# The decays of q computed in half tiles among the projection fills, and every second scan state rescaled by ACT

**Trace summary.** How to read it: one execution, slowest core, us unless ns; L and a number is a source line. 1 busy time by engine, 2 the same in 40 slices (tenths; PEclk the granted TensorE clock), 3 DMA queues, 4 the chain that set the end, 5 groups by cost and what they waited for, 6 DMA issues and landing times.

```text
span 1315.8 us, 22713 instructions; the slowest of 8 cores (1311.5 to 1315.8 us)
## 1 busy us (share of the span) xinstructions
PE 1097.9 (83%) x8198; PEld 554.9 (42%) x8198; DVE 633.0 (48%) x1191; ACT 503.5 (38%) x705; POOL 421.8 (32%) x797
## 2 busy tenths in 40 slices
PE   1299949998879778888788877878789989999994
PEld 0144424443334344545353545444444434444441
DVE  4411101112758665868686777777646441111113
ACT  3311101112778745555464656464411251111111
POOL 5524362343211224142423333241422222332410
PEclk9599969999889788989898989989899989999997
DMA  9976994577252146060606152432479436463633
GB/s 199 158 96 88 131 137 68 83 126 136 38 74 33 9 61 81 14 87 18 87 16 85 25 77 33 67 45 44 65 117 196 65 40 88 64 87 45 73 38 128
DMA packets 116029, 102.76 MB, mean 78 GB/s; under 512 B 16208, under 2 KB 110672, under 8 KB 115920
## 3 DMA queue, kind: packets, MB, share of 16 engines
q0 software_dynamic: 100368, 79.94, 46.6%
q1 hardware_dynamic: 15552, 21.36, 5.0%
HBM read 168.57 MB, written 12.58 MB: 138 GB/s over the span
## 4 chain that ended last, share of the span: by engine, by line
PE 69%; DVE 10%; ACT 8%; issue 7%; DMA 4%; POOL 1%; SPq 1%; DVEq 0%; ACTq 0%; POOLq 0%
PE ps L383 23%; PE ps L422 12%; PE ps L548 9%; PE ps L451 4%; PE ps L369 2%; DMA t_ring<-w_gu 2%; DMA t_xT<-xT 2%; PE ps L742 2%; PE ps L751 2%; PE ps L585 2%; PE ps L582 2%; PE ps L622 2%; PE ps L614 1%; PE ps L586 1%; DVE t_arena L1246 1%
## 5 line engine op out<-in xcount | busy, mean ns | idle before, releaser
L383 PE MATMUL ps<-t_uT,t_ring 128*128 128x512 bf16 x1408 | 312.7, 385 | 16.1 <-DMA t_ring<-w_gu 11.4
L383 PEld LDWEIGHTS ps<-t_uT,t_ring 128*128 128x128 bf16 x1408 | 139.0, 99 | 188.3 <-issue 27.2
L548 PE MATMUL ps<-t_uT,t_ring 128*128 128x512 bf16 x736 | 182.4, 392 | 13.0 <-DVE t_scr L1194 10.3
L1084 DVE TENSOR_TENSOR t_arena<-t_scrb,ps 128x1024 bf16<-128x1024 bf16 x44 | 53.7, 1221 | 260.0 <-PE ps L383 243.1
L422 PE MATMUL ps<-t_arena,t_ring 128*128 128x512 bf16 x704 | 153.9, 379 | 0.0
L1427 POOL DMA_DIRECT2D t_ring<-w_gu x176 | 93.1, 604 | 168.2 <-PE ps L383 95.2
L818 ACT ACTIVATE t_scrb<-ps 128x1024 bf16<-128x1024 f32 x44 | 45.1, 1025 | 261.8 <-PE ps L383 261.8
L1451 POOL COPY t_arena<-t_cb 128x256 bf16<-128x256 bf16 x80 | 43.0, 566 | 282.2 <-PE ps L622 282.2
L786 ACT ACTIVATE t_scrb<-t_xT 128x512 bf16<-128x512 f32 x64 | 37.5, 624 | 212.8 <-PE ps L358 120.7
L1427 POOL DMA_DIRECT2D t_ring<-w_down x128 | 67.7, 569 | 125.2 <-PE ps L383 82.3
L1077 DVE SCALAR_TENSOR_TENSOR t_xT<-ps,t_modx,t_xT 128x512 f32<-128x512 f32 x48 | 36.1, 751 | 148.7 <-PE ps L422 131.3
(11 more groups left out here) (206 smaller groups left out, 1646.5 us busy)
## 6 DMA issues: line engine op xcount, KB each, us to landing
t_ring<-w_gu POOLq DMA_DIRECT2D x176, 128.0 KB, 6.5
t_ring<-w_ada POOLq DMA_DIRECT2D x144, 128.0 KB, 7.4
t_ring<-w_down POOLq DMA_DIRECT2D x128, 88.0 KB, 3.4
t_ring<-w_cxab POOLq DMA_DIRECT2D x64, 128.0 KB, 9.0
t_ring<-w_qkv POOLq DMA_DIRECT2D x48, 128.0 KB, 6.6
t_xT<-xT SPq DMA_DIRECT2D x8, 512.0 KB, 19.5
x_s<-t_xT SPq DMA_DIRECT2D x8, 512.0 KB, 4.2
t_ring<-w_zg POOLq DMA_DIRECT2D x64, 64.0 KB, 3.7
```

Source lines behind the costliest of these rows:

```text
L383: i = e.matmul(ps[:, half * 512:(half + 1) * 512], lhsT=r[:, o:o + 128], rhs=uT[:, c, half * 512:(half + 1) * 512], start=(c == 0), stop=( ...
L548: m_ = e.matmul(b, lhsT=r[:, part * 1024 + c * 128:part * 1024 + (c + 1) * 128], rhs=uT[:, c, cols], start=(c == 0), stop=(c == 7))
L1084: e.tensor_tensor(out=hT[:, ft, :], in0=scrb[ft % 2][:], in1=pst[(2 * ft + 1) % 3][:], op=ALU.mult).then_inc(*hm.up((l, ft)))
```

**Old kernel.**

- time, median of 3 runs: 1320.59 us (1317.3 to 1321.71)
- profiled execution, its own time: 1317.43 us
- its span, slowest core (3): 1315.8 us; other cores from 1311.5
- PE busy: 1097.9 us (83%)
- DVE, ACT, POOL busy: 633.0, 503.5, 421.8 us
- 310 to 460 us (24 tiles of k, q, v): PE 124.49, DVE 95.65, ACT 113.02 us; clock 0.88
- 572 to 634 us (one head): PE 50.85, DVE 45.94, ACT 34.38 us; clock 0.94
- 941 to 1010 us (last scan, tail): PE 55.92, DVE 34.33, ACT 14.63 us; clock 0.95

**Computes.**

```python
proj = u @ p['w_in']
y_a = (bg * _conv_rows(cg * xa, p['conv_w'], n_rows)) @ p['conv_out_w']
qkv = silu(_conv_rows(qkv, p['dn_conv_w'], n_rows))
q = _l2norm(q) * (DN_HEAD_DIM ** -0.5); k = _l2norm(k)
# per head and direction, by chunks of tokens
decay = exp(where(incl, gc[:, None] - gc[None, :], -inf))
lower = where(strict, (kb @ k.T) * decay, 0)
u, w = triangular_solve(lower + eye, [v * beta, kb * exp(gc)])
a_intra = where(incl, (q @ k.T) * decay, 0)
q_dec = q * exp(gc)
k_dec = k * exp(gc[-1] - gc)
def step(s, inp):
    v_new = u_i - w_i @ s
    o_i = q_dec_i @ s + a_i @ v_new
    s = s * exp(gc[-1]) + k_dec_i.T @ v_new
o = o_f + flip(o_b)
o = o * rsqrt(mean(o * o) + EPS) * dn_norm_w * silu(z)
y_b = o @ p['dn_out_w']
mix = (sigmoid(ga) * y_a + sigmoid(gb) * y_b) @ p['w_o']
```

**Modification.** In the head loop the decays of q no longer fill PSUM tiles 0 and 1 at a head's start. They become four fills of 512 columns, H0 to H3 (two halves of two directions), in the two rotating banks, each emptied by ACT with its exponential, and DVE multiplies them with q at merge level 2. A head starts with the fills T and C0, and k·k waits for the copies of w of the head before. X0 and X1 are multiplied within the second group; A and G change places, D moves one level on. The rescaled state of every second scan step is written by ACT (signal s_seg) in place of DVE. Squares of k and q and the silu of v rotate through four buffers in place of two, and square sums and v's turns come a tile later, with three turns of v at the end. After the loop, one product of the tail goes ahead of the last scan, and for three output tiles the products of heads 0 to 6 go ahead of head 7's.

```diff
@@ -225,7 +225,7 @@
         for h in range(H):
-            for name in ("T", "C0", "C1", "X0", "X1", "Z0", "Z1", "A0", "A1", "D", "G0", "G1", "B0", "B1"):
+            for name in ("T", "C0", "C1", "H0", "X0", "X1", "H1", "H2", "H3", "Z0", "Z1", "G0", "G1", "A0", "D", "A1", "B0", "B1"):
                 if h > 0 or name[0] not in "ZG":
@@ -236,6 +236,9 @@
+        sqb = [scrb[0][:], scrb[1][:], flat(ktok), zs]
...
@@ -500,23 +503,22 @@
             row_columns()
-            square_sum(0)
             for i in range(3, 24):
...
                 qkv_half(i, 1).then_inc(*pa_mm.up(i))
-                if i == 6:
+                if i == 8:
                     row_sums()
-                if i < 18:
-                    square_sum(i - 2)
+                if i < 19:
+                    square_sum(i - 3)
                 else:
-                    v_turn(i - 18)
-                if i == 21:
+                    v_turn(i - 19)
+                if i == 22:
                     row_turn(0)
-            v_turn(6)
             row_turn(1)
-            v_turn(7)
+            for h in (5, 6, 7):
+                v_turn(h)
@@ -529,7 +531,11 @@
                 b = fill_bank(key)
-                if name == "T":
+                if name[0] == "H":
+                    d, cols = int(name[1]) // 2, half_of("H" + str(int(name[1]) % 2))[0]
+                    q.wait_ge(*sel_done.at((h, 1)))
+                    m_ = e.matmul(b, lhsT=sel[0:48, d, 0, :], rhs=fr[0][0:48, cols], start=True, stop=True)
+                elif name == "T":
                     for t in range(8):
@@ -548,18 +554,9 @@
-            def decays(h):
-                for d in range(2):
-                    if d == 0:
-                        q.wait_ge(*sel_done.at((h, 1)))
-                    q.wait_ge(*(w_act.at((h - 1, d)) if h > 0 else pa_dve.at((21 + d, "r"))))
-                    for half in range(2):
-                        i = e.matmul(pst[d][:, half * 512:(half + 1) * 512], lhsT=sel[0:48, d, 0, :], rhs=fr[0][0:48, half * 512:(half + 1) * 512], start=True, stop=True)
-                    i.then_inc(*gc_mm.up((h, d)))
...
                 if g == 0:
-                    q.wait_ge(*gc_act.at((h, 0)))
+                    q.wait_ge(*(w_act.at((h - 1, 0)) if h > 0 else pa_dve.at((21, "r"))))
                 else:
@@ -572,7 +569,8 @@
                         if g == 0:
-                            q.wait_ge(*gc_act.at((h, 1)))
+                            q.wait_ge(*(w_act.at((h - 1, 1)) if h > 0 else pa_dve.at((22, "r"))))
+                            q.wait_ge(*sel_done.at((h, 1)))
                         else:
@@ -646,13 +644,13 @@
                     if h > 0:
-                        q.wait_ge(*s_new.at((h - 1, 1, 7)))
+                        q.wait_ge(*s_seg.at((h - 1, 1, 7)))
                         q.wait_ge(*ho_dve.at((h - 1, "n")))
...
                 else:
-                    q.wait_ge(*s_new.at((h, 1, n - 1)))
+                    q.wait_ge(*(s_new if n % 2 else s_seg).at((h, 1, n - 1)))
                 for d in range(2):
@@ -681,36 +679,51 @@
             for h in range(H):
-                decays(h)
                 fill(h, "T")
+                fill(h, "C0")
                 for g in range(2):
...
                         scan_v(h - 1, g)
-                    fill(h, ("C0", "X0")[g])
+                    fill(h, ("C1", "X1")[g])
                     exponent(h, g, "a")
...
                         scan_os(h - 1, g)
-                    fill(h, ("C1", "X1")[g])
+                    fill(h, ("H0", "H1")[g])
+                    fill(h, ("X0", "H2")[g])
                 merge_m(h, 0)
+                fill(h, "H3")
                 if h > 0:
...
                         scan_v(h - 1, lv + 1)
-                    name = ("Z1", "A0", "A1", "G0", "G1", "B0")[lv - 1]
+                    name = ("Z1", "G0", "G1", "A0", "A1", "B0")[lv - 1]
                     if h > 0 or name[0] not in "ZG":
...
                         scan_os(h - 1, lv + 1)
-                    if lv == 3:
+                    if lv == 4:
                         fill(h, "D")
...
+            def dn_out(n, heads):
+                j = n - 10
+                ps, r, c0 = tail_pair(n), slot(("dn_out", j // 4)), (j % 4) * 128
+                q.wait_ge(*loaded(("dn_out", j // 4)))
+                q.wait_ge(*(ya.at(n - 5) if n < 13 else mi_b.at(n - 13)))
+                for half in range(2):
+                    for c in heads:
+                        q.wait_ge(*ho_dve.at((c, "og")))
+                        i = e.matmul(t4(ps[:, half * 512:(half + 1) * 512]), lhsT=r[:, c * 512 + c0:c * 512 + c0 + 128], rhs=kq[c][:, half * 4:half * 4 + 4, 0, :],
+                                     start=(c == 0), stop=(c == 7))
+                if heads[-1] == 7:
+                    i.then_inc(*yb_mm.up(j))
...
@@ -752,14 +756,19 @@
+            tail(0)
             for n in range(8):
                 scan_v(7, n)
-                tail(n)
+                tail(n + 1)
                 scan_os(7, n)
-            tail(8)
+            tail(9)
             out_norm(7)
-            for n in range(9, 18):
-                tail(n)
...
+            for part in (range(7), range(7, 8)):
+                for n in range(10, 13):
+                    dn_out(n, part)
+            for n in range(13, 18):
+                dn_out(n, range(8))
             for j in range(NT):
@@ -856,12 +865,12 @@
                     q.wait_ge(*pa_act.at((i, "silu")))
-                    if i >= 2:
-                        q.wait_ge(*sq_mm.at(i - 2))
-                    e.activation(out=tiles8(scrb[i % 2][:]), in_=dst, func=AF.Square).then_inc(*pa_act.up((i, "sq")))
+                    if i >= 4:
+                        q.wait_ge(*sq_mm.at(i - 4))
+                    e.activation(out=tiles8(sqb[i % 4]), in_=dst, func=AF.Square).then_inc(*pa_act.up((i, "sq")))
                 else:
-                    q.wait_ge(*(sq_mm.at(i - 2) if i < 18 else vt_mm.at(i - 18)))
-                    e.activation(out=scrb[i % 2][:], in_=scr[i % 2][:], func=AF.Silu).then_inc(*pa_act.up((i, "silu")))
+                    q.wait_ge(*(sq_mm.at(i - 4) if i < 20 else vt_mm.at(i - 20)))
+                    e.activation(out=sqb[i % 4], in_=scr[i % 2][:], func=AF.Silu).then_inc(*pa_act.up((i, "silu")))
...
@@ -914,10 +924,17 @@
                     return
-                cols, tt = half_of(name)
+                cols, tt = half_of(name[0] + str(int(name[1]) % 2))
                 if name[0] == "C":
...
                     e.activation(out=scr[0][:, cols], in_=b, func=AF.Identity).then_inc(*f_act.up(key))
+                elif name[0] == "H":
+                    d = int(name[1]) // 2
+                    if h == 0:
+                        q.wait_ge(*st_x.at(7))
+                    elif h >= 2:
+                        q.wait_ge(*sc_o.at((h - 2, 7)))
+                    e.activation(out=qd[h % 2][d][:, tt, :], in_=t4(b), func=AF.Exp).then_inc(*f_act.up(key))
                 elif name[0] == "Z":
@@ -938,15 +955,6 @@
-            def decays(h):
-                if h == 0:
-                    q.wait_ge(*st_x.at(7))
-                for d in range(2):
-                    q.wait_ge(*gc_mm.at((h, d)))
-                    if h >= 2:
-                        q.wait_ge(*sc_o.at((h - 2, 7)))
-                    e.activation(out=flat(qd[h % 2][d]), in_=pst[d][:], func=AF.Exp).then_inc(*gc_act.up((h, d)))
@@ -976,6 +984,11 @@
             def scan(h, n):
+                if n % 2 == 1:
...
+                    for d in range(2):
+                        q.wait_ge(*s_out.at((d, h * 4 + n // 2)))
+                        e.activation(out=Sbf[d][n % 2][:], in_=So32[d][:], func=AF.Identity, scale=cl[:, 5:6]).then_inc(*s_seg.up((h, d, n)))
                 if n < 4:
@@ -994,25 +1007,26 @@
             for h in range(H):
-                decays(h)
                 fill(h, "T")
...
                     exponent(h, g, "y")
+                    fill(h, ("C0", "H0")[g])
                     exponent(h, g, "a")
...
                     if g == 0:
-                        fill(h, "C0")
                         fill(h, "C1")
+                    else:
+                        fill(h, "H1")
+                        fill(h, "H2")
                 for lv in range(1, 7):
                     if lv == 1:
-                        if h > 0:
-                            fill(h, "Z0")
+                        fill(h, "H3")
+                    if lv == 2:
                         conv_mid(h)
-                    else:
-                        name = ("Z1", "A0", "A1", "G0", "G1")[lv - 2]
-                        if h > 0 or name[0] == "A":
-                            fill(h, name)
+                    name = ("Z0", "Z1", "G0", "G1", "A0", "A1")[lv - 1]
+                    if h > 0 or name[0] == "A":
+                        fill(h, name)
                     merge_r(h, lv)
@@ -1023,11 +1037,11 @@
                 scan(7, n)
-                if n == 1:
```

(59 more changed lines are left out.)

**Outcome.**

| | before | changed |
|---|---|---|
| time, median | 1321.09 us (1317.3 to 1321.71) | 1304.14 us (1302.89 to 1307.24) |
| profiled execution, its own time | 1317.43 us | 1303.60 us |
| span, slowest core | 1315.8 us (core 3) | 1302.0 us (core 0) |

TensorE's waits in the changed kernel, slowest core: us in total, times, longest. They answer to the earlier trace rows.

What follows compares the result with a forecast made beforehand. A ring of waits, not one engine's throughput, was taken as the bound: in-order TensorE stops for PSUM tiles ACT or DVE has not emptied. 31 + 7 + 5.5 + 5 - 21 = 27.5 us gave 1293; predicted 1292 us, range 1275 to 1310.

Steps and rivals of the forecast that it cites:

- the loop, which was forecast to bring 17 us net: Head loop: 31 us off at the heads' starts and 7 us off the conv wait, against 21 us given back.
- ACT's rescale: Head loop, scan: ACT makes the rescaled state behind merge evacuations; the 9.8 us wait may grow by 0.5 us per head.
- The wait at a head's start: First k·k product waits for ACT's exponential of q's decays, 21.8 us over 8 heads; 3.3 us per head taken as gain.
- Half rate: Products after the head's first k·k run at half rate; 0.6 us per head taken as gain.
- The fills' wait for DVE's conv product: Head loop: this 10.3 us wait gets other work before it, 7 us off.
- The step that failed: two rotating banks: Head loop: short decay products share the two banks, so the next half waits, a loss of about 0.8 us per head.
- q's multiplication by DVE between merge levels: Head loop: two DVE operations move between merge levels and delay a scan step, a loss of about 1.3 us per head.
- The q, k, v stage: Waits of 7.7 and 5.9 us shrink with four buffers, but three turns of v stand at the end: 5 us off.
- The tail: After the loop: the last output norm's 5.7 us wait is covered by products of the first seven heads, 5.5 us off.

**Why the forecast had the direction right and the gain too large.**

**The main cause.** The kernel got faster mostly outside the head loop. With the q, k, v stage alone put back, the changed kernel took 1313.0 us in place of 1304.1: the stage is worth 8 to 9 of the 17 us. With the head loop alone put back it took 1307.4 us: the loop, which was forecast to bring 17 us net, brings 3.3, within the scatter. The rest, some 5 us, is the tail's, by subtraction and by the traces (5.6 us, below). So the total came into the range in part by luck: the loop brought 14 us less than forecast and the q, k, v stage 3 to 4 more.

**The loop's 3 us are a gain and a loss.** With the rescaled state made by DVE again the changed kernel took 1294.7 us. So the rest of the loop's change is worth 12.7 us (1307.4 less 1294.7), and ACT's rescale costs 9.4 of them. In the kernel before, with its old order, the rescale by ACT alone costs 5.6 us (1327.0 against 1321.4). It was forecast at 0.5 us a head, 4 us: less than half of what it measured in the changed kernel. The profile shows why: TensorE waits 15.8 us in all for the state from ACT and 6.8 us where DVE makes it. At scan steps 3 and 5 the state is asked for while ACT empties the banks of the merge level; at step 3 the scan's product starts 1.86 us after DVE began the fp32 state, and 1.15 us after it when DVE goes on with the rescale itself. With step 1 alone back on DVE, where ACT stood idle 2.48 us for the state with decay exponentials behind it, the kernel took 1304.7 us: that wait of ACT cost nothing that shows in the end. The Trainium skill, "ScalarE: Activation LUTs", section "Rules for kernel authors", says to use VectorE for multiplications; by that rule the trace agrees, 0.48 us for the two on DVE against 0.71 on ACT, though most of the 0.71 us by which the product starts later here is ACT's queue.

**The wait at a head's start went away as forecast.** ACT's decay exponential was put at 3.3 us a head, which is 26 us; the profile before has 21.8 us for all eight. Half rate was put at 0.6 us a head, and was worth more: TensorE's time for k·k and the exponents in the loop fell from 93.9 to 79.7 us (core 3), 1.8 us a head. Together they came to 36 us, where 31 were forecast. The changed trace has no wait before k·k, and in the head shown its first product takes 0.60 us as the later ones do. The fills' wait for DVE's conv product, 10.3 us before, of which 7 were forecast to go, is gone from the changed trace too.

**The step that failed: two rotating banks.** The short decay products were said to make the next half wait 0.8 us a head. TensorE's waits for ACT's decay exponentials and its copy of C1 are 11.7, 11.3 and 8.4 us, 3.9 us a head. A decay product fills a bank in 0.2 to 0.4 us, but the bank comes free only when ACT, in its order, has done the exponents ahead and then 0.6 us of its own. With the 32 products left out, and ACT's 32 exponentials kept in place, the kernel took 1273.2 us, 31 us less. On core 3 its loop is 33 us shorter: 10 us are the products' own time, 7 the rate of the fills and 16 idle time. The products' own time is no new cost, as the kernel before had them too (28 in its loop, 8.3 us); the other 23 us come with their place among the fills. So most of the 36 us won at the heads' starts was paid back there. What the banks, the exponentials' place in ACT's queue and the rate are worth one by one was not run.

**Half rate came along.** The granted clock in the loop rose from 0.92 to 0.95 only. The fill Z0, behind waits of 1.26, 1.65 and 0.30 us, took 3.44 us, which is 1.2 GHz, where the same fill takes 1.89 at 2.4 GHz; without the decay products it took 1.89, at a loop clock of 0.97. The Trainium skill, "TensorE: Matmul & The Clock Gate", section "A second HAM failure mode: psum-queue depth-cycling", describes short idle times between groups of products that cycle through PSUM banks and bring the slow clock back; this trace agrees, with the numbers above.

**Two waits were not foreseen.** The scan's first product of a head now comes before the output norm of the head before is written: 10.5 us in all, 1.38 us in a head of the loop. In the old order the wait of 3.29 us stood ahead of it and most likely hid it. Merge level 0 reaches DVE's work too early: 10.4 us in all, 0.4 before. There the fills' order seems to be the reason: a fill of 1.89 us (X1) stood just ahead of it before, and two decay products of 0.60 us together stand there now. Neither was tried alone.

**q's multiplication by DVE between merge levels**, put at 1.3 us a head, was not tried alone. The merge levels' waits for DVE show no sign of it: with the rescale back on DVE, as before, they are 9.4 and 5.8 us, where the kernel before has 9.1 and 7.3.

**The q, k, v stage was undervalued:** 5 us forecast, 8 to 9 measured. Of the two waits that four buffers were to shrink, the one for squares went from 5.9 to 3.3 us, but that of v's turns did not: 7.7 before, 7.9 now. The wait for DVE's row sums, 4.7 us, went away, and 3.4 us at a turn of rows came. TensorE's busy time fell by 3.5 us (108.69 to 105.24) although a fill of 3.30 us stands where the decay products took 1.88, as fewer products run at half rate: the 16 products of a tile take 3.61 us at full rate, and before they took 5.30 us three times and 4.75 once, now 5.13 us once. The sum left out that saving and the row sums.

**The tail came out as large as forecast, over another wait.** The 5.7 us were taken for the wait for the last output norm, to be covered by products of the first seven heads. In the trace they stand at the start of the last scan, whose first product waits for the output norm of head 6, and what covers them is the tail's first tile (16 products, 3.62 us), now ahead of the scan. Before:

```profile
940.36 0.59 PE L680 MATMUL ps<-t_scrb,t_cb 128*128 128x512 bf16 x2
946.68 0.37 PE L657 MATMUL ps<-t_arena,t_xT 128*128 128x128 bf16 x2 [5.73 <-DVE t_rstd L1294]
```

Changed (core 3):

```profile
927.92 3.62 PE L372 MATMUL ps<-t_uT,t_ring 128*128 128x512 bf16 x16
933.80 0.27 PE L655 MATMUL ps<-t_arena,t_xT 128*128 128x128 bf16 x2 [2.27 <-DVE t_rstd L1304]
```

So 3.5 of the 5.7 us are gone. The wait for the last norm itself was 1.5 us, and is gone. With the new tail behind the old loop, the stretch from the last k·k through the output products took 5.6 us less on core 3 (127.5 to 121.9), close to the 5.5 forecast, but partly by luck, as the reason was another. In the changed kernel the same stretch took 124.4 us: 2.5 us are lost again, mostly to the new order in the second half of head 7. The tail was not undone alone in the changed kernel.

**What to carry to other kernels.**

A stop taken away from an in-order engine shows the next ones behind it: before counting it as won, list for each product moved into the gap who frees its bank, and where that stands in the other engine's queue. A short product in a small rotation of banks costs more than its own time: the time until its bank is emptied comes on top. Work moved to a less busy engine belongs there only if its result isn't the next link of a chain: ask what that engine does at the moment the input comes, not how busy it is on average.

**What had not been expected of the hardware.**

ACT's longest wait for the state was not the costly one: its 2.48 us at scan step 1 brought nothing when taken away (1304.7 against 1304.1 us), while giving steps 3, 5 and 7 back to DVE as well brought 10.0 us (1304.7 less 1294.7). There ACT does not wait for the state; the state waits for ACT, and TensorE for both, 1.15 us at step 3 and 0.57 at step 5.
